# Second norm's mean square from three sums, the transposed h by products with diagonal matrices, and one-operation outputs

## The diff under test

Let x be the residual rows, t the gated product `mix * gate * g_post_mix` without its root, and r the root's inverse of the first norm. The new row is x + r t, and its mean square is S_xx + 2 r S_xt + r r S_tt. Three sums are taken: S_xx and one half of S_tt on ScalarE while the output projection's second half runs, the other half of S_tt within the step `norm`, and S_xt by a multiply with a sum on VectorE. The transposed h is made by two products a slice, x with a diagonal of q and t with a diagonal of r q, where q is the second root's inverse, in place of one transpose a slice. The residual rows are updated after `hT2`, as only the end needs them. At the end the gain is multiplied in ahead of the root, and a half of y is one operation. The block of the first up product is loaded two blocks earlier.

```diff
@@ -160,7 +160,7 @@
 LOADS.remove(("V", 1, 0))
 LOADS.insert(LOADS.index(("ada", 1)), ("V", 1, 0))
 LOADS.remove(("own", "up", 0, 0))
-LOADS.insert(LOADS.index(("ada", NADA - 1)), ("own", "up", 0, 0))
+LOADS.insert(LOADS.index(("ada", LATE)), ("own", "up", 0, 0))
 for st in LOADS:
     if st[0] == "ada":
         for h in range(2):
@@ -607,6 +608,12 @@
                 else:
                     act.wait_ge(mean_ready, n - 1)
                 act.activation(y, x, ACT.Sqrt).then_inc(rooted, 1)
+
+            def gained(n):
+                freed(act, ("own", "out", n))
+                act.wait_ge(summed, 1 if n == 0 else 4)
+                act.activation(xn_rows[0:M, 0:512], t_rows[0:M, 512 * n:512 * n + 512], ACT.Square, scale=D ** -0.5,
+                               accum_out=ssum[0:M, 2 + n:3 + n]).then_inc(summed, 1)
 
             ahead = follower(split)
             for i, st in enumerate(STEPS):
@@ -751,20 +758,20 @@
                     n = st[2]
                     b = full(act, st[:3])
                     if n:
-                        act.wait_ge(summed, n)
-                    act.activation(xn_rows[0:M, 0:512], b[0:M, :], ACT.Square, accum_out=ssum[0:M, n:n + 1]).then_inc(summed, 1)
+                        act.wait_ge(summed, 3)
+                    act.activation(xn_rows[0:M, 0:512], b[0:M, :], ACT.Square, scale=D ** -0.5, accum_out=ssum[0:M, n:n + 1]).then_inc(summed, 1)
                     if n == 0:
+                        gained(n)
+                        act.wait_ge(xr_in, 16)
+                        act.wait_ge(summed, 2)
+                        act.activation(xn_rows[0:M, :], x_rows[0:M, :], ACT.Square, scale=D ** -0.5, accum_out=ssum[0:M, 4:5]).then_inc(summed, 1)
                         act.wait_ge(ones_set, 1)
 
                         act.activation(seed[:, 0:1], ones[:, 0:1], ACT.Sqrt)
                 if kind == "norm":
                     root(2, nrm[0:M, 0:1], nrm[0:M, 1:2])
+                    gained(1)
                     ahead(i)
-                    for h in range(2):
-                        act.wait_ge(updated, h + 1)
-                        act.wait_ge(summed, 2 + h)
-                        act.activation(xn_rows[0:M, 0:512], x_rows[0:M, 512 * h:512 * h + 512], ACT.Square,
-                                       accum_out=ssum[0:M, 2 + h:3 + h]).then_inc(summed, 1)
                     root(3, nrm[0:M, 0:1], nrm[0:M, 1:2])
                     act.activation(seed[:, 1:2], ones[:, 0:1], ACT.Gelu_apprx_tanh)
                 if kind == "hT2":
@@ -799,8 +806,8 @@
                 if kind == "end":
                     for j in range(2):
                         b = full(act, ("down", j))
-                        act.wait_ge(summed, 4 + j)
-                        act.activation(xn_rows[0:MO, 0:512], b[0:MO, :], ACT.Square, accum_out=ssum[0:MO, 4 + j:5 + j]).then_inc(summed, 1)
+                        act.wait_ge(summed, 5 + j)
+                        act.activation(xn_rows[0:MO, 0:512], b[0:MO, :], ACT.Square, scale=D ** -0.5, accum_out=ssum[0:MO, 6 + j:7 + j]).then_inc(summed, 1)
                     root(4, nrm[0:MO, 0:1], nrm[0:MO, 1:2])
 
         @block.vector
@@ -828,10 +835,24 @@
 
             def row_root(n, c0, rows, k):
                 dve.wait_ge(summed, k)
-                mark(dve.tensor_tensor(nrm[rows, 2:3], ssum[rows, c0:c0 + 1], ssum[rows, c0 + 1:c0 + 2], ALU.add))
-                mine()
-                dve.tensor_scalar(nrm[rows, 0:1], nrm[rows, 2:3], 1.0 / D, EPS, ALU.mult, ALU.add).then_inc(mean_ready, 1)
-                inverse_root(n, nrm[rows, 0:1], nrm[rows, 1:2], nrm[rows, 3:4], nrm[rows, 4:5], nrm[rows, 5:6])
+                dve.scalar_tensor_tensor(nrm[rows, 0:1], ssum[rows, c0:c0 + 1], EPS, ssum[rows, c0 + 1:c0 + 2], ALU.add, ALU.add).then_inc(mean_ready, 1)
+
+            def row_inverse(n, rows, out):
+                inverse_root(n, nrm[rows, 0:1], nrm[rows, 1:2], nrm[rows, 3:4], nrm[rows, 4:5], nrm[rows, out:out + 1])
+
+            def gain(n):
+                key, c = ("own", "out", n), slice(512 * n, 512 * n + 512)
+                dve.tensor_tensor(t_rows[0:M, c], bank[BANK[key][0]][0:M, :], gg[0][0:M, c], ALU.mult).then_inc(free(key), 1)
+
+            def times_x(n):
+                c = slice(512 * n, 512 * n + 512)
+                freed(dve, ("own", "out", n))
+                mark(dve.tensor_tensor_reduce(t2_rows[0:M, :], x_rows[0:M, c], t_rows[0:M, c], 2.0 / D, 0.0, ALU.mult, ALU.add, cross[0:M, n:n + 1]))
+
+            def h2_low(j):
+                c = slice(4 * j, 4 * j + 4)
+                dve.wait_ge(h2_hid, j + 1)
+                dve.tensor_tensor(h2_lo[:, c, :], h2f[:, c, :], h2_hi[:, c, :].bitcast(F32), ALU.subtract).then_inc(h2_lod, 1)
 
             def gains(dst, scale0, g0, ks):
                 v = vec[:, g0 + ks.start:g0 + ks.stop].unsqueeze(2).to_broadcast([P, ks.stop - ks.start, 2])
@@ -1005,20 +1026,35 @@
                     mark(dve.scalar_tensor_tensor(mT_lo[:, c, 0:MO], b[:, :, HALO:], 0.5, mT_hi[:, c, 0:MO].bitcast(F32), ALU.mult, ALU.subtract))
                     mine()
                     dve.scalar_tensor_tensor(mT_lo[:, c, MO:], b[:, :, 0:HALO], 0.5, mT_hi[:, c, MO:].bitcast(F32), ALU.mult, ALU.subtract).then_inc(free(st), 1)
+                if st == ("own", "out", 0, 1):
+                    full(dve, st[:3])
+                    dve.wait_ge(summed, 1)
+                    gain(0)
+                    dve.wait_ge(xr_in, 16)
+                    times_x(0)
+                    dve.wait_ge(summed, 3)
+                    mark(dve.tensor_scalar(cross[0:M, 3:4], ssum[0:M, 4:5], 1.0, EPS, ALU.mult, ALU.add))
                 if kind == "norm":
-                    dve.wait_ge(xr_in, 16)
-                    row_root(2, 0, slice(0, M), 2)
-                    for h in range(2):
-                        c, key = slice(512 * h, 512 * h + 512), ("own", "out", h)
-                        dve.scalar_tensor_tensor(t_rows[0:M, c], bank[BANK[key][0]][0:M, :], nrm[0:M, 5:6], gg[0][0:M, c],
-                                                 ALU.mult, ALU.mult).then_inc(free(key), 1)
-                        freed(dve, key)
-                        dve.tensor_tensor(x_rows[0:M, c], x_rows[0:M, c], t_rows[0:M, c], ALU.add).then_inc(updated, 1)
-                    dve.wait_ge(updated, 2)
-                    row_root(3, 2, slice(0, M), 4)
-                    for h in range(2):
-                        c = slice(512 * h, 512 * h + 512)
-                        dve.tensor_scalar(xn_rows[0:M, c], x_rows[0:M, c], nrm[0:M, 5:6], None, ALU.mult).then_inc(xn_ready, 1)
+                    rows = slice(0, M)
+                    row_root(2, 0, rows, 4)
+                    gain(1)
+                    times_x(1)
+                    row_inverse(2, rows, 5)
+                    mark(dve.tensor_tensor(cross[rows, 2:3], cross[rows, 0:1], cross[rows, 1:2], ALU.add))
+                    dve.wait_ge(summed, 5)
+                    mark(dve.tensor_tensor(nrm[rows, 2:3], ssum[rows, 2:3], ssum[rows, 3:4], ALU.add))
+                    mine()
+                    r = nrm[rows, 5:6]
+                    mark(dve.scalar_tensor_tensor(nrm[rows, 6:7], nrm[rows, 2:3], r, cross[rows, 2:3], ALU.mult, ALU.add))
+                    mine()
+                    mark(dve.scalar_tensor_tensor(nrm[rows, 7:8], nrm[rows, 6:7], r, cross[rows, 3:4], ALU.mult, ALU.add))
+                    mine()
+                    dve.tensor_scalar(nrm[rows, 0:1], nrm[rows, 7:8], EPS, None, ALU.max).then_inc(mean_ready, 1)
+                    row_inverse(3, rows, 8)
+                    mark(dve.tensor_tensor(nrm[rows, 9:10], r, nrm[rows, 8:9], ALU.mult))
+                    mark(dve.tensor_scalar(diag[rows, 0, :], ident[rows, 0:M], nrm[rows, 8:9], None, ALU.mult))
+                    mine()
+                    dve.tensor_scalar(diag[rows, 1, :], ident[rows, 0:M], nrm[rows, 9:10], None, ALU.mult).then_inc(xn_ready, 1)
                     ahead(i)
                 if kind == "hT2":
                     dve.wait_ge(misc_in, 32)
@@ -1032,6 +1068,8 @@
                         mark(dve.tensor_tensor(own, b[:, :, 0:OWN], a0, ALU.mult))
                         mark(dve.tensor_tensor(dec, b[:, :, OWN:MO], a_f[:, c, 1:2], ALU.mult))
                         dve.tensor_tensor(halo, b[:, :, MO:M], a_f[:, c, 0:1].to_broadcast([P, 4, HALO]), ALU.mult).then_inc(free(("hT2", j)), 1)
+                        if j:
+                            h2_low(0)
                         mine()
                         freed(dve, ("hT2", j))
                         mark(dve.tensor_tensor(own, own, b0, ALU.add))
@@ -1040,10 +1078,11 @@
                         mine()
 
                         dve.tensor_scalar(halo, halo, halo_on[:, 0:1], None, ALU.mult).then_inc(h2_ready, 1)
-                    for j in range(2):
-                        c = slice(4 * j, 4 * j + 4)
-                        dve.wait_ge(h2_hid, j + 1)
```

(26 more changed lines are left out.)

## The computation

```python
def rms_norm(x, g):
    y = x * lax.rsqrt(jnp.mean(x * x, axis=-1, keepdims=True) + EPS)
    return y * g
...
mix = (jax.nn.sigmoid(z_pool) * y_pool + jax.nn.sigmoid(z_att) * y_att) @ w_out
x = x + gate_m * rms_norm(mix, g_post_mix)
h = rms_norm(x, g_pre_ffn) * (1 + scale_f) + shift_f
hu_ext = jnp.concatenate([conv_hist, h @ w_up], axis=1)
hc = b_conv
for j in range(CONV_W):
    hc = hc + hu_ext[:, j:j + T] * w_conv[j]
a, b = jnp.split(hc, 2, axis=-1)
ffn = (jax.nn.gelu(a, approximate=True) * b) @ w_down
x = x + gate_f * rms_norm(ffn, g_post_ffn)
```

## Where the time went without the edit

| what | value |
| --- | --- |
| time, 2 runs | 452.22 and 464.03 us |
| time of the profiled execution | 449.27 us |
| its span in the trace | 446.9 us |
| TensorE busy | 393.4 us (88%) |
| VectorE busy | 268.7 us (60%) |
| ScalarE busy | 233.6 us (52%) |
| mean DMA rate | 272 GB/s |

### Its profile

How to read it: one execution, slowest core, us unless ns; L and a number is a source line. 1 busy time by engine, 2 the same in 40 slices (tenths; PEclk the granted TensorE clock), 3 DMA queues, 4 the chain that set the end, 5 groups by cost and what they waited for, 6 DMA issues and landing times.

```text
span 446.9 us, 6136 instructions; the slowest of 8 cores (441.1 to 446.9 us)
## 1 busy us (share of the span) xinstructions
PE 393.4 (88%) x2360; PEld 264.9 (59%) x2360; DVE 268.7 (60%) x437; ACT 233.6 (52%) x288; POOL 36.0 (8%) x42
## 2 busy tenths in 40 slices
PE   0958989899999999999988989997849889989993
PEld 0634656587986888765755659763425555555551
DVE  1088463434315222234686775698568999999983
ACT  2435553625124203144738535764475898898751
POOL 0000000000000000000000000000000233443800
PEclk9965999999999999999999999998959999999997
DMA  7999399999999999995999999699999999999501
GB/s 187 321 350 298 144 243 263 305 302 273 297 284 273 308 294 292 280 289 176 293 247 269 301 254 328 184 309 332 327 330 341 360 324 330 314 324 329 193 2 24
DMA packets 17970, 121.73 MB, mean 272 GB/s; under 512 B 3035, under 2 KB 3419, under 8 KB 4723
## 3 DMA queue, kind: packets, MB, share of 16 engines
q1 hardware_dynamic: 17154, 119.75, 87.8%
q10 hardware_dynamic: 788, 1.60, 1.1%
HBM read 120.13 MB, written 12.28 MB: 296 GB/s over the span
## 4 chain that ended last, share of the span: by engine, by line
PE 46%; DVE 16%; DMA 15%; issue 10%; ACT 9%; SPq 2%; POOL 1%; DVEq 0%; ACTq 0%; POOLq 0%
PE bank L1099 10%; PE bank L1100 9%; PE bank L1101 9%; DVE w_lo L815 8%; DMA raw<-in_w_v 8%; PE bank L1196 8%; ACT w_hi L601 5%; DMA raw<-in_w_ada 5%; DMA raw<-in_w_q 2%; PE bank L1295 2%; PE bank L1269 2%; PE bank L1184 1%; DVE cv L1061 1%; PE bank L1170 1%; DVE cv L1066 1%
## 5 line engine op out<-in xcount | busy, mean ns | idle before, releaser
L815 DVE TENSOR_TENSOR w_lo<-raw,w_hi 128x2048 fp32r<-128x2048 f32 x73 | 166.8, 2296 | 103.6 <-ACT w_hi L601 103.2
L601 ACT ACTIVATE w_hi<-raw 128x2048 fp32r<-128x2048 f32 x73 | 139.6, 1915 | 67.8 <-DMA raw<-in_w_v 19.2
L1099 PE MATMUL bank<-w_hi,h_hi 128*67 128x512 f32 (+1 forms) x168 | 70.2, 418 | 11.9 <-DVE w_lo L815 8.8
L1101 PE MATMUL bank<-w_hi,h_lo 128*67 128x512 f32 (+1 forms) x168 | 67.7, 403 | 0.0
L1100 PE MATMUL bank<-w_lo,h_hi 128*67 128x512 f32 (+1 forms) x168 | 67.6, 403 | 0.0
L589 POOL TENSOR_TENSOR gT_hi<-gm,cv 128x130 fp32r<-128x130 f32 x11 | 21.4, 1946 | 340.4 <-ACT gm L793 340.4
L1099 PEld LDWEIGHTS bank<-w_hi,h_hi 128*67 128x67 f32 (+1 forms) x168 | 27.6, 164 | 32.3 <-issue 22.7
L1196 PE MATMUL bank<-h_hi,w_hi 128*128 128x258 f32 (+1 forms) x160 | 35.0, 284 | 0.0
L1101 PEld LDWEIGHTS bank<-w_hi,h_lo 128*67 128x67 f32 (+1 forms) x168 | 27.5, 164 | 12.7 <-issue 0.8
L1196 PE MATMUL bank<-h_lo,w_hi 128*128 128x258 f32 (+1 forms) x160 | 34.8, 282 | 0.0
L1196 PE MATMUL bank<-h_hi,w_lo 128*128 128x258 f32 (+1 forms) x160 | 34.7, 282 | 0.0
(11 more groups left out here) (191 smaller groups left out, 526.8 us busy)
## 6 DMA issues: line engine op xcount, KB each, us to landing
raw<-in_w_ada SPq DMA_DIRECT2D x24, 1024.0 KB, 17.5
raw<-in_w_up SPq DMA_DIRECT2D x22, 1024.0 KB, 11.2
raw<-in_w_down SPq DMA_DIRECT2D x11, 1024.0 KB, 7.4
raw<-in_w_z SPq DMA_DIRECT2D x8, 1024.0 KB, 20.3
out_cache<-in_cache SPq DMA_DIRECT2D x18, 414.0 KB, 15.9
raw<-in_w_v SPq DMA_DIRECT2D x6, 1024.0 KB, 14.6
raw<-in_w_q SPq DMA_DIRECT2D x6, 1024.0 KB, 16.6
raw<-in_w_k SPq DMA_DIRECT2D x6, 1024.0 KB, 20.3
```

The costliest lines, as they stand in the source:

```text
L601: act.activation(w_hi[n % SLOTS][:, :], raw[BUF[s]][:, :], ACT.Copy).then_inc(hi_act, 1)
L815: dve.tensor_tensor(w_lo[n % SLOTS][:, :], raw[BUF[s]][:, :], w_hi[n % SLOTS][:, :].bitcast(F32), ALU.subtract).then_inc(lo_dve, 1)
L1099: pe.matmul(out, hi[:, kt, cols], a, start=first and j == 0, stop=False)
L1101: ins_ = pe.matmul(out, lo[:, kt, cols], a, start=False, stop=last and j == len(kts) - 1)
```

## Expected

A serial chain across VectorE, ScalarE and TensorE, from output projection to first up product, was taken to set the time. Losing 2.0 us and gaining 1.4 gave +0.6 on 449.3; with timed runs a little above, 450.5 us, range 445.5 to 456.0.

## Timing with the edit

The edit cost 0.76% of the run time.

| | before | after |
| --- | --- | --- |
| time, median of 10 and 12 runs | 451.28 us | 454.27 us |
| time of the profiled execution | 449.27 us | 453.42 us |
| its span in the trace | 446.9 us | 451.3 us |

The change makes the kernel slower: the ratio to before is 1.0076, with a 95% interval of 1.0054 to 1.0098, which is 3.4 us on 450. (Executions near 464 us, of either kernel, ran in a slower state of the chip; they are in the medians and left out of the ratio.)

What follows compares the result with a forecast made beforehand.

Steps and rivals of the forecast that it cites:

- no change beyond 2%: Whole kernel: the time stays within 2% of before, chance 0.76, against faster 0.10 and slower 0.14.
- a net of +0.6 us: Whole kernel: 2.0 us lost at the first up product against 1.4 us gained at the end, on 449.3 us.
- The squares hold the split back by 2.9 us: ScalarE before the first up block's split: two squares and a wait cost 2.9 us; the norm starts near 323.0.
- The chain from the norm's start to the diagonals takes 4.9 us: From norm to diagonals: 4.9 us, against 6.9 to the scaled rows before, without two residual updates and squares.
- Sixteen products take 3.9 us: TensorE before the first up product: 16 products replace 8 transposes and take 3.9 us against 1.13.
- The first up product moves by 2.0 us: Start of the up stage: the first up product moves from 331.4 to about 333.4, 2.0 us lost.
- The end gains 1.4 us: End of the kernel: two additions of 0.69 us leave the chain, 1.4 us gained.
- A late start is handed on to the end: Up stage: VectorE sets its pace, so a delay of the chain before it reaches the kernel's end.
- The way to the other side: Up stage: VectorE's slack and TensorE's earlier full clock absorb the delay, the shorter end remains, 447.5 us; faster 0.10.

## Afterwards

### Why the prediction fell short

**Main cause.** The kernel is 0.76% (3.4 us) slower because its first up product comes 4.36 us later, while the end is only 1.01 us shorter. The delay is two losses less one gain. The norm starts 2.66 us later, because two new squares and a wait stand ahead of a weight block's split into high and low part on ScalarE, and VectorE does its half of that split (the low part) ahead of the norm. From the diagonals to the first up product it takes 3.93 us more, because 16 products with diagonal matrices at half the clock took 7.07 us where eight transposes had taken 1.13; 2.01 us of this is taken back behind them, as the scale and shift of the first half (4 of 8 slices) now run beside the second half's products and its low part comes earlier. The norm's own arithmetic is 2.23 us shorter. Each loss was shown by taking it away alone: with the squares moved out of the split's way the ratio to the kernel before is 0.9977, with transposes in place of the products it is 0.9984, and with both 0.9919.

The prediction forecast no change beyond 2%, at 450.5 us, by a net of +0.6 us. The 2% bound held, and the small loss that it added up had the right sign, but the change is a clear slowdown and the net was 3.4 us.

- *The squares hold the split back by 2.9 us.* Right in mechanism and nearly in size: 2.66 us.
- *The chain from the norm's start to the diagonals takes 4.9 us.* Right: 4.71 to the end of the second diagonal, 4.86 to the first product.
- *Sixteen products take 3.9 us.* This is the step that failed. The price was read from eight products of nearly this shape in an earlier stage (the pool), 1.95 us, and these ran at a granted clock of 1.00. With TensorE kept busy through the wait by 20 extra products, the 16 did take 3.77 us. But here TensorE waits 4.77 us ahead of them, the granted clock is 0.50 (1.2 GHz) when they start, and they took 7.07 us. The trace of before already showed a clock of 0.50 behind a like wait of 4.34 us, under the transposes and after them (327.2 to 331.4). Priced at that clock, at twice the pool's time, the estimate would have been 7.8 us. The Trainium skill, in "TensorE: Matmul & The Clock Gate", Part 1, tells of these two levels and that the clock follows how busy the array has been; the drop in the 4.77 us wait agrees.
- *The first up product moves by 2.0 us.* It moved by 4.36. The terms that are named do not add up to 2.0: 2.9 later at the norm, 2.0 less in its chain (6.9 to 4.9) and 2.8 more for the products (3.9 in place of 1.13) make 3.7. The other 1.7 us were taken off without a name. The trace has such a term, the 2.01 us taken back behind the products, so the 2.0 came near the truth here by a step that was not argued. Measured, the terms are 2.66 - 2.23 + 5.94 - 2.01 = 4.36. With 7.07 for the products in place of 3.9, the forecast of 2.0 becomes 5.2 us, and so the mis-sized term explains the miss and a little more.
- *The end gains 1.4 us.* It gained 1.01. The two additions are gone, and the two halves of y take 1.45 us less, but the second half's outputs are issued 0.38 us later behind their data than before, since the queue is still issuing those of the first half, and 0.06 us is lost ahead of them.
- *A late start is handed on to the end.* Right: from the first up product to the end of the span it took 115.49 us before and 114.55 after. That is 0.94 us less, the 1.01 us of the end but for 0.07. In four runs in which the first up product came 3.3 to 6.7 us earlier than in the changed kernel (with the squares moved, with transposes, with both, and with TensorE kept busy), its move against the kernel before and the 1.0 us of the end give the measured change to within half a microsecond. The way to the other side, that slack or an earlier full clock absorbs the delay, did not come about: behind the products the first up block still ran at 0.50 (over its first 4.6 us).

How the losses combine is shown as well. The single gains, 4.24 and 3.92 us of the first up product's start, overlap by 1.5 us: with both edits it starts 6.69 us earlier. An earlier norm also shortens TensorE's wait to 2.05 us, and then nearly half of the products run before the clock falls. Nor is the clock the products' whole price: from the norm's start to the first up product it took 9.66 us with the products at full clock, and 9.01 with transposes at half of it.

### What to carry to other kernels

Work that is "known early" is not free on an engine that keeps its written order: look at which instruction stands next in that order, and who waits for it; here moving two squares by a few lines was worth 1% of the kernel. An exchange of vector work for TensorE work behind a wait is to be priced at the clock that the trace grants behind that wait, and by its own count of weight loads: here 32 for 16 small float32 products against 8 for eight transposes. Of a change of three ideas, run each alone: here the three sums, the earlier low part and the shorter end win 0.8%, and the products and the place of the two squares turned that into a loss.

### What the runs showed of the hardware

A busy TensorE did not win the clock back. Through 6.9 us of the 16 small products with the diagonals, with PE busy for 6.87 us of them and a weight load always under way, the granted clock stayed at 0.50, and it rose only in the up block behind. With the two squares moved out of the split's way TensorE waited only 2.05 us ahead of the products; they began at full clock and lost it while they ran without a gap (stretches of that kernel, columns PE, PEld, DVE, ACT, POOL busy, granted clock, DMA share, GB/s):

```profile
325.80:327.40 1.60, 1.60 (x15) 1.60 (x15) 0.00 (x0) 0.92 (x2) 0.00 (x0) 1.00 1.01 317
327.40:331.20 3.80, 3.80 (x20) 3.73 (x18) 1.38 (x7) 0.43 (x1) 0.00 (x0) 0.51 0.97 317
```

The Trainium skill says in the same Part 1 of "TensorE: Matmul & The Clock Gate" that activity releases the throttle. Here 6.9 us of products that the profile shows as busy did not release it, and the measurement decides. In the second of the two stretches the clock fell under busy products; whether it answered to them or to the wait of 2.05 us before them is not shown. Why these products did not win the clock back stays open.
